# Depthwise convolution of a Conformer block: diagonal taps on three engines, or Toeplitz blocks loaded by DMA

## The edit

The convolution's taps on TensorE become Toeplitz blocks. 64 features times two token phases (even, odd) fill the 128 rows; one 128 by 128 block, made on the host, holds the taps of one delay for both phases, so a matmul over 128 columns does the work of two taps (bar the edges) for 64 features. The blocks are loaded by DMA into a ring of four (10 or 12 delays, 0.66 or 0.79 MB each, 16 loads). TensorE covers 19 taps of blocks 0 to 4 and 23 of blocks 5 to 7; VectorE does the other 12 or 8 and four strided adds; GpSimd does no taps, and no longer splits the second halves of the `conv_in` weights, which VectorE does. ScalarE copies the gated input into the two phases instead of making diagonals. The layer norm is taken about a centre: the mean over the first six blocks. Means and variances are summed by a matrix filled with 1/1024, which leaves them in every row. Padding keeps every activation tile that TensorE reads 192 bytes from the weight ring modulo 512; by the declared widths only `conv_act` of them moves.

```diff
-CONV_PE_LAST = 20
-CONV_PE, CONV_POOL = 12, 4
+CONV_DELAYS = [10] * 5 + [12] * 3
+CONV_WIDTH = max(CONV_DELAYS) * P
+CONV_PE = 2 * min(CONV_DELAYS) - 1
+CONV_RING = 4
+CONV_MOST = 6
-POOL_SHARE = ("w_in", "wkv_x", "conv_in")
+POOL_SHARE = ("w_in", "wkv_x")
+        sb("conv_align", 16, F32, conf_scope)
         conv_act = Operand("conv_act", KT, conf_scope)
...
+            def load_toeplitz(b):
+                if b == 0:
+                    kept(sp, "down0", 3)
+                if b >= CONV_RING:
+                    sp.wait_ge(S["conv_pe"], b - CONV_RING + 1)
+                s = b % CONV_RING
+                width = CONV_DELAYS[b // 2] * P
+                sp.dma_start(toep_ring[s][:, 0:width], dram["conv_toep"][b][:, 0:width]).then_inc(S[f"toep{s}_in"], 16)
...
             def convolve(k):
-                for i in range(n_pe):
-                    pe.wait_ge(S["conv_diag"], TAPS_BEFORE[k] + i + 1)
-                    m = mm(bank[:, 0:T], ring[:, i * P:(i + 1) * P], u[:, k, i:i + T], i == 0, i == n_pe - 1)
-                m.then_inc(S["conv_pe"], 1)
+                pe.wait_ge(S["conv_phases"], k + 1)
+                if k >= 3:
+                    pe.wait_ge(S["conv_done"], k - 2)
+                delays = CONV_DELAYS[k]
+                for half in range(2):
+                    b = 2 * k + half
+                    toep, out = toep_ring[b % CONV_RING], bank[:, half * P:(half + 1) * P]
+                    pe.wait_ge(S[f"toep{b % CONV_RING}_in"], 16 * (b // CONV_RING + 1))
+                    for d in range(delays):
+                        m = mm(out, toep[:, d * P:(d + 1) * P], phases[:, b, d:d + P], d == 0, d == delays - 1)
+                    m.then_inc(S["conv_pe"], 1)
+
+            def conv_mean(k):
+                pe.wait_ge(S["conv_done"], k + 1)
+                out = banks[4][:, 0:T] if k < CONV_MOST else banks[4][:, T:2 * T]
+                m = mm(out, const("ones_d"), convt[:, k, :], k == 0, k in (CONV_MOST - 1, KT - 1))
...
+            def conv_variance(k):
+                m = mm(banks[2][:, 0:T], const("ones_d"), tiles(squares)[:, k, :], k == 0, k == KT - 1)
...
                 for n in range(8):
                     pair("conv_in", n, unit + n, h, h_ready(4) if n == 0 else None, before.get(n))
-                    if n >= 5 and n % 2 == 1:
-                        conv_sums((n - 5) // 2)
+                    if n >= 3:
+                        conv_mean(n - 3)
                     if n >= 2:
                         convolve(n - 2)
                 convolve(6)
-                conv_sums(2)
+                conv_mean(5)
                 convolve(7)
-                conv_sums(3)
-                pe.wait_ge(S["conv_mean_diag"], 2)
-                spread(banks[3], 0).then_inc(S["conv_mean"], 1)
-                for p in range(KT // 2):
+                for p in range(CONV_MOST // 2):
                     pe.wait_ge(S["conv_squared"], p + 1)
-                    m = ones_sums(banks[2], tiles(squares), 2 * p, p == 0, p == KT // 2 - 1)
-                m.then_inc(S["conv_squares_summed"], 1)
-                pe.wait_ge(S["conv_root_diag"], 2)
-                spread(banks[2], T).then_inc(S["conv_root_spread"], 1)
+                    conv_variance(2 * p)
+                    conv_variance(2 * p + 1)
+                conv_mean(6)
+                pe.wait_ge(S["conv_squared"], CONV_MOST // 2 + 1)
+                conv_variance(6)
+                conv_mean(7)
+                pe.wait_ge(S["conv_squared"], CONV_MOST // 2 + 2)
+                conv_variance(7)
...
+            def conv_add(k):
+                last_step()
+                dve.wait_ge(S["conv_pe"], 2 * k + 2)
+                for half in range(2):
+                    rows = slice(half * HALF, (half + 1) * HALF)
+                    for phase in range(2):
+                        src = banks[5 + k % 3][phase * HALF:(phase + 1) * HALF, half * P:(half + 1) * P]
+                        dst = convt[rows, k, phase:T:2]
+                        m = dve.tensor_tensor(dst, src, dst, ALU.add)
+                m.then_inc(S["conv_done"], 1)
...
             def conv_norm():
...
+                dve.tensor_tensor(tiles(squares)[:, last, :], convt[:, last, :], centre, ALU.subtract).then_inc(S["conv_last_centred"], 1)
                 dve.wait_ge(S["conv_mean"], 1)
+                step.add(dve.tensor_scalar(off, most, 1.0 - KT / CONV_MOST, None, ALU.mult))
+                last_step()
+                step.add(dve.tensor_tensor(off, off, rest, ALU.add))
+                last_step()
+                step.add(dve.tensor_tensor(mean, off, centre, ALU.add))
+                step.add(dve.tensor_tensor(off_sq, off, off, ALU.mult))
+                last_step()
+                dve.wait_ge(S["conv_centred"], CONV_MOST // 2 + 1)
+                subtract(0)
+                subtract(1)
                 dve.wait_ge(S["conv_squares_summed"], 1)
+                dve.scalar_tensor_tensor(out=var, in0=banks[2][:, 0:T], scalar=LN_EPS, in1=off_sq, op0=ALU.add,
+                                         op1=ALU.subtract).then_inc(S["conv_var"], 1)
+                subtract(2)
+                subtract(3)
                 dve.wait_ge(S["conv_root"], 1)
+                step.add(dve.reciprocal(inverse, root))
...
                     conv_in(n)
+                    if n < 7:
+                        low(unit + n + 3)
                     if n >= 2:
                         conv_taps(n - 2)
-                    low(unit + n + 3)
+                        conv_add(n - 2)
...
-            for n in range(8):
-                low_second_half(UNIT_AT["conv_in", n])
-                if n >= 5:
-                    conv_taps(n - 5)
-            for k in range(3, KT):
-                conv_taps(k)
+            conv_centred()
...
+            def conv_phases(k):
+                for half in range(2):
+                    rows = slice(half * HALF, (half + 1) * HALF)
+                    act.wait_ge(S["conv_u"], k + 1)
+                    for phase in range(2):
+                        m = act.activation(phases[phase * HALF:(phase + 1) * HALF, 2 * k + half, U_PAD // 2:],
+                                           u[rows, k, U_PAD + phase:U_PAD + T:2], ACT.Copy)
+                m.then_inc(S["conv_phases"], 1)
```

More of the change, by code:

```diff
@@ L34 @@
 CONV_TAPS = 31
-CONV_PE_LAST = 20
-CONV_PE, CONV_POOL = 12, 4
+CONV_DELAYS = [10] * 5 + [12] * 3
+CONV_WIDTH = max(CONV_DELAYS) * P
+CONV_PE = 2 * min(CONV_DELAYS) - 1
+CONV_BLOCKS = D // HALF
+CONV_RING = 4
+CONV_MOST = 6
 NSA_HEADS, NSA_GROUPS, NSA_DIM = 16, 4, 64
@@ L64 @@
     ("norm_final_g", KT), ("norm_mix_2", 2 * KT), ("norm_ffn_2", 2 * KT), ("conv_b_in", 2 * KT),
-    ("conv_w_dw", CONV_TAPS * KT), ("conv_b_dw", KT), ("ln_g", KT), ("ln_b", KT),
+    ("conv_w_dw", (CONV_TAPS - CONV_PE) * KT), ("conv_b_dw", KT), ("ln_g", KT), ("ln_b", KT),
     ("q_gain", 1), ("k_gain", 3), ("cmp_b1", 2), ("cmp_pos", 2 * CMP_BLOCK), ("b_i", 1), ("b_f", 1),
@@ L76 @@
 C32 = [("ident", P), ("ones", P), ("half_cols", 2), ("rotate", P), ("pick", ML_HEADS * P),
-       ("cmp_seen", NT * CMP_W), ("inv_freq", 1), ("head_rows", NSA_R)]
+       ("cmp_seen", NT * CMP_W), ("inv_freq", 1), ("head_rows", NSA_R), ("ones_d", P)]
 C16 = [("ident16", P), ("distance", 2 * P), ("slopes", ATT_HEADS * P), ("causal", P),
@@ L206 @@
 SIGNALS = """
-vecs_in consts_in positions_in mem_in x0_in x1_in x2_in x3_in slot0_in slot1_in slot2_in slot3_in w1_in stored
+vecs_in consts_in positions_in mem_in x0_in x1_in x2_in x3_in slot0_in slot1_in slot2_in slot3_in w1_in w2_in toep0_in toep1_in toep2_in toep3_in stored
 weights_hi weights_lo weights_lo_pool half_done lin_done lin_read_dve lin_read_act
@@ L218 @@
 twice_gain twice_squared twice_summed twice_inverse twice_root twice_diag twice_spread twice_rows
-conv_gate conv_u conv_diag conv_pe conv_pool conv_out_of conv_done conv_sums conv_mean_diag conv_mean
-conv_centred conv_squared conv_squares_summed conv_inverse conv_root conv_root_diag conv_root_spread
+conv_gate conv_u conv_phases conv_pe conv_done conv_most conv_mean conv_centre conv_last_centred conv_less_mean
+conv_centred conv_squared conv_squares_summed conv_var conv_root
 conv_scaled conv_silu conv_hi conv_lo
@@ L257, in build @@
         c16 = sb("c16", C16_N, BF16)
-        w2 = sb("w2", 2 * P)
         small = sb("small", SMALL)
@@ L264, in build @@
         scale_rows = sb("scale_rows", T)[:, :]
+        sb("align", 24)
         banks = [ctx.enter_context(nc.psum_tensor(f"bank{i}", [P, BANK], F32)) for i in range(8)]
@@ L321, in build @@
         gate_rows = sb("gate_rows", 7 * T, F32, mix_scope)
-        gm2 = sb("gm2", 2 * T, F32, mix_scope)
+        gm_end = sb("gm_end", T, F32, mix_scope)
         G = slice(0, ML_HEADS)
@@ L364, in build @@
         convt = tiles(conv)
+        sb("conv_align", 16, F32, conf_scope)
         conv_act = Operand("conv_act", KT, conf_scope)
-        diag_ring = [sb(f"conv_diag{i}", CONV_PE_LAST * P, F32, conf_scope) for i in range(2)]
```

(161 more changed lines are left out.)

6 lines of the change are left out of this document (removed).

## What the kernel has to compute

```python
u = a * sigmoid(g)                       # a, g: the two halves of h @ w_in + b_in
y[t, c] = b_dw[c] + sum(w_dw[i, c] * u[t - 30 + i, c] for i in range(31))
y = layer_norm(y) * ln_g + ln_b          # over the 1024 features, eps 1e-5
out = silu(y) @ w_out
```

## The kernel as it stood

| what | value |
|---|---|
| median of 3 runs | 1181.46 us (1178.45 to 1184.75) |
| the profiled execution, its time | 1179.83 us |
| its span | 1178.0 us |
| TensorE busy | 1133.4 us (96%) |
| VectorE busy | 792.8 us (67%) |
| ScalarE busy | 570.8 us (48%) |
| GpSimd busy | 157.1 us (13%) |
| mean DMA rate | 148 GB/s, 174.10 MB in all |
| chain that ended last | TensorE 80%, VectorE 15%, ScalarE 2% |

### Profiler output for the unedited kernel

How to read it: one execution, slowest core, us unless ns; L and a number is a source line. 1 busy time by engine, 2 the same in 40 slices (tenths; PEclk the granted TensorE clock), 3 DMA queues, 4 the chain that set the end, 5 groups by cost and what they waited for, 6 DMA issues and landing times.

```text
span 1178.0 us, 21157 instructions
## 1 busy us (share of the span) xinstructions
PE 1133.4 (96%) x8998; PEld 1088.4 (92%) x8998; DVE 792.8 (67%) x1245; ACT 570.8 (48%) x994; POOL 157.1 (13%) x109
## 2 busy tenths in 40 slices
PE   7999999899999999997699999999999999999998
PEld 6889899899999999986699999999998779999998
DVE  4788556848988655999567666564757765766653
ACT  5557345535444455446455444444326655545432
POOL 3334201010000003865110000011000001000000
PEclk9999999999999998998699999998989999999999
DMA  9333334414554564222035553565422002655452
GB/s 360 139 129 120 132 143 163 160 71 169 196 209 158 172 214 172 73 72 75 33 108 211 183 200 128 196 240 213 146 103 107 2 1 108 215 187 196 130 193 84
DMA packets 27311, 174.10 MB, mean 148 GB/s; under 512 B 3024, under 2 KB 3536, under 8 KB 11088
## 3 DMA queue, kind: packets, MB, share of 16 engines
q1 hardware_dynamic: 26928, 168.55, 40.3%
q10 hardware_dynamic: 288, 4.19, 0.9%
HBM read 171.68 MB, written 1.05 MB: 147 GB/s over the span
## 4 chain that ended last, share of the span: by engine, by line
PE 80%; DVE 15%; ACT 2%; issue 1%; DMA 1%; SPq 0%; ACTq 0%; DVEq 0%
PE bank L480 79%; DVE conv L1434 5%; DVE low_ring L1087 3%; PE bank L899 1%; DMA w<-in_cmp_w 1%; DVE nsa_small L1604 1%; ACT high_ring L1894 1%; DVE mqk L1181 1%; DVE nsa_w L1630 0%; DVE u L1454 0%; ACT nsa_w L2167 0%; DVE kc L1228 0%; DVE conv L1437 0%; DVE norm_diag L1112 0%; DVE x L1422 0%
## 5 line engine op out<-in xcount | busy, mean ns | idle before, releaser
L1894 ACT ACTIVATE high_ring<-raw_ring 128x1024 fp32r<-128x1024 f32 (+2 forms) x346 | 318.8, 969 | 377.6 <-PE bank L480 373.6
L480 PE MATMUL bank<-h_hi,high_ring 128*128 128x256 f32 (+1 forms) x1584 | 448.5, 283 | 8.1 <-DVE h_lo L1107 8.1
L480 PE MATMUL bank<-h_lo,high_ring 128*128 128x256 f32 (+1 forms) x1584 | 444.4, 281 | 0.0
L480 PE MATMUL bank<-h_hi,low_ring 128*128 128x256 f32 (+1 forms) x1584 | 444.1, 280 | 0.0
L1087 DVE TENSOR_TENSOR low_ring<-raw_ring,high_ring 128x1024 fp32r<-128x1024 f32 (+3 forms) x319 | 352.6, 1144 | 118.5 <-ACT high_ring L1894 118.3
L480 PEld LDWEIGHTS bank<-h_hi,high_ring 128*128 128x128 f32 (+1 forms) x1584 | 302.3, 191 | 10.3 <-issue 7.1
L480 PEld LDWEIGHTS bank<-h_lo,high_ring 128*128 128x128 f32 (+1 forms) x1584 | 302.6, 191 | 0.5 <-issue 0.2
L480 PEld LDWEIGHTS bank<-h_hi,low_ring 128*128 128x128 f32 (+1 forms) x1584 | 302.6, 191 | 0.3
L480 PE MATMUL bank<-hidden_hi,high_ring 128*128 128x256 f32 x528 | 145.7, 276 | 0.0
L480 PE MATMUL bank<-hidden_lo,high_ring 128*128 128x256 f32 x528 | 145.7, 276 | 0.0
L480 PE MATMUL bank<-hidden_hi,low_ring 128*128 128x256 f32 x528 | 145.7, 276 | 0.0
(11 more groups left out here) (297 smaller groups left out, 1642.3 us busy)
## 6 DMA issues: line engine op xcount, KB each, us to landing
raw_ring<-in_ffn_in SPq DMA_DIRECT2D x44, 1024.0 KB, 4.8
raw_ring<-in_w_up SPq DMA_DIRECT2D x22, 1024.0 KB, 4.8
raw_ring<-in_ffn_out SPq DMA_DIRECT2D x32, 704.0 KB, 4.0
raw_ring<-in_w_in SPq DMA_DIRECT2D x11, 1024.0 KB, 8.0
raw_ring<-in_w_down SPq DMA_DIRECT2D x16, 704.0 KB, 4.1
raw_ring<-in_nsa_in SPq DMA_DIRECT2D x10, 1024.0 KB, 7.0
raw_ring<-in_wkv_x SPq DMA_DIRECT2D x8, 1024.0 KB, 4.8
raw_ring<-in_conv_in SPq DMA_DIRECT2D x8, 1024.0 KB, 4.9
```

Source lines behind the costliest of these rows:

```text
L480: return pe.matmul(out, lhs, rhs, start=start, stop=stop, skip_group_check=True)
L1894: act.activation(hi[:, ks, :], raw[:, ks, :], ACT.Copy).then_inc(S["weights_hi"], 1)
```

## A guess before measuring

It took VectorE to pace the Conformer stage; 13 us from the stage, 7 behind the last add and 1 at the output projection's start sum to 21 us less: 1160 us, range 1149 to 1173.

## On the chip

Change in run time: -1.1%.

The changed kernel took 1165.03 us (median of 4 runs, 1157.47 to 1173.70) against 1180.21 us before (4 runs): a ratio of 0.9886, 95% interval 0.9842 to 0.9930 (the two medians alone give 0.9871). Its four times stand in two groups, 1157.5 and 1157.7, then 1172.4 and 1173.7. So the change is faster beyond both intervals, by 1.1% in the first comparison and 2.5% in the second. The profiled execution took 1157.47 us, its span is 1155.4 us; the one before had 1178.0 us.

What follows compares the result with a forecast made beforehand.

Steps and rivals of the forecast that it cites:

- VectorE paces this stage: Between about 465 and 585 us VectorE sets the pace, busy 19.29 of 20 us; TensorE, full at first, has slack later.
- each multiply-add gets shorter: VectorE's 76 remaining multiply-adds, without GpSimd's taps beside them: from 636 ns to an estimated 0.55 us, 6.5 us less.
- 13 us for the stage: Conformer stage: 13 us less in all, with about 12.5 us less net work on VectorE.
- the multiply-adds: VectorE in the stage: 20 of 96 gone, 12.7 us less, and the 76 left shorter, another 6.5 us.
- the adds: VectorE in the stage: four strided adds per block for two plain ones, perhaps 1 us more in all.
- The weight halves that VectorE took over: GpSimd's halves of the weight split, five inside the stage at 1.14 us: 5.7 us more on VectorE.
- Its price for the Toeplitz matmuls: TensorE's taps in the stage: 344 half-wide records at 119 to 132 ns, 41 to 45 us, against 53.4 us before.
- the sums for the mean: TensorE in the stage: eight matmuls for the mean add some 4 us.
- The way in which the time could have ended slower: Half-wide records still cost 238 ns: taps 82 us, TensorE paces the stage, 29 us longer, about 1192 us; slower 0.05.
- the layer norm: Behind the last add, to the first output projection: 17.4 us becomes an estimated 10.5 us, 7 us less.
- the start of the output projection: 24.93 us for 185 matmuls, where 113 ns each would give 20.9; may return 1 us.
- nothing there changes much: Outside the stage TensorE streams one matmul per 113 ns (1,282 in 145 us), and little was to change.

Runs made afterwards that it cites:

- the second: Changed kernel with no edit, run again beside the kernel before on one chip: 1151.87 us (6 runs) against 1181.64 us (11 runs), ratio 0.9749.

## Review

### Why the prediction came out on the right side, and where its terms missed

The main cause of the measured gain is VectorE's work in the Conformer stage: from the last tile of h to the first output projection the time fell from 136.7 to 109.0 us, 27.7 us less (24.5 of them behind the first gate tile), and most of it is VectorE's taps: its multiply-adds went from 96 at 636 ns (61.0 us) to 76 at 513 ns (39.0 us). Three kernels that each put one part back took longer from the first gate tile to the projection: by 10.8 us with twenty taps back on VectorE, by 7.9 us with GpSimd's taps beside it, by 3.5 us with the old layer norm. No run put two parts back together.

The prediction said that VectorE paces this stage. That held. With nine and eleven Toeplitz delays per block, so that VectorE did 104 taps as before (84 in the changed kernel), the stretch grew by 12.3 us (10.8 behind the first gate tile) although TensorE had 20 matmuls fewer, and TensorE's wait for VectorE's adds went from 3.4 to 14.3 us. In the changed kernel TensorE is close behind: it is busy for 80.7 of the 85.0 us from the first gate tile to the last add.

It said that each multiply-add gets shorter once GpSimd runs no taps beside it, to an estimated 0.55 us. The mechanism held; the size was too cautious, 513 ns. With GpSimd's old taps of six blocks put back, into a tile that nobody read, the mean rose to 593 ns and the stretch by 6.3 us (7.9 behind the first gate tile). The Trainium skill, in "SBUF — State Buffer", section "Who interferes with whom", gives VectorE and GpSimd a shared pair of ports, held by one of them for a whole instruction; an add with two inputs in SBUF is a case of it. The traces agree: 636 and 593 ns beside GpSimd's taps, 513 without them. What makes the 43 ns between the first two is not shown; no run put back GpSimd's taps of the last two blocks or its weight halves.

It gave 13 us for the stage from the first gate tile to the last add; the trace has 17.5 (102.5 to 85.0 us). The mis-sized terms are the multiply-adds (22.0 us less, where 19.2 were counted) and the adds, now four strided ones per block: 9.3 us as against 9.2, where 1 us more was counted. The gating multiplications, which were not counted, became 1.3 us shorter. The weight halves that VectorE took over cost it 3.4 us there (14 at 16.5 us against 11 at 13.1), not 5.7, since the last unit's split moved behind the norm.

It had no term for the part ahead of the first gate tile, which came 3.2 us sooner after the last tile of h. Before, TensorE was idle there for 1.4 us, waiting for two small matrices that took VectorE 2.59 us beside GpSimd's split of a weight half, and 0.48 us once GpSimd did no such half. The rest goes with the mean granted clock, 0.80 before and 0.88 after, and is not shown to be a gain of the change: with Toeplitz blocks this part took between 12.0 us (at 1.00) and 15.4 us (at 0.78). ScalarE's twelve diagonals of 3.60 us are gone from it as well, but no trace shows that TensorE waited for them.

Its price for the Toeplitz matmuls, 119 to 132 ns a record, was close: 115 ns (344 in 39.6 us); the sums for the mean took 5.2 us, not 4. The way in which the time could have ended slower, 238 ns a record because the weight load sets the rate, is out. (Its 29 us on top of 1160 make 1189, not the 1192 that was written; nothing else rests on it.)

For the layer norm it gave 7 us, and the gap behind the last add did fall from 17.4 to 10.4 us. But that is not what the norm is worth. With the old norm put back under the Toeplitz blocks, the stretch was only 3.6 us longer (3.5 behind the first gate tile): the old norm saves 3.8 us in front of the last add, where the new one has GpSimd centring beside VectorE (two adds at 1.39 us; 2.1 us over all multiply-adds) and sums on TensorE, whose share was not separated.

It gave 1 us for the start of the output projection, then at a low clock. 178 matmuls took 23.37 us after the change and 187 took 24.93 before, 131 against 133 ns each: a third of a microsecond.

In sum the stretch became 27.7 us shorter, where the forecast had 20 for it and 1 behind it. In the profiled executions the span fell by 22.6 us: 27.7 less in the stretch, 4.2 more ahead of it (where one feed-forward stretch ran at a lower rate, see below) and 0.9 more behind. That the first median came out at 1165.03 us, near the 1160 forecast, is therefore in part luck: two misses of opposite sign. The step that failed on the other side is "nothing there changes much", said of the rest of the kernel. Each feed-forward stretch runs at 444 or at 427 matmuls in 50 us, at the same granted clock, and one at the lower rate costs about 7 us (two executions of the same kernel, 1155.4 and 1162.3 us of span, differ in just that). The trace before has all three at the higher rate, the profiled one after has one at the lower. A second set of runs gave 1151.87 us, 0.9749 of before (0.9713 to 0.9785). That the two runs near 1173 us had lower rates throughout would fit, but they left no trace, and it isn't shown.

In the feed-forward stretches the change's paddings are no gain over the kernel before; they keep its place. Without them the kernel took 1191.02 us (1190.00 to 1192.10), 1.0093 of before: in the one trace every feed-forward stretch ran at 419 in 50 us, and the whole gain of the stage was lost.

### What to carry to other kernels

Where a vector engine paces a stage, moving taps off it counts twice when the engine that shared them with it falls silent too; price both, and test the neighbour alone by letting it work into a tile that nobody reads. A shorter gap behind the last step is worth only what its work doesn't take back in front of it: undo that part alone. When widths of constant tables change, look where the tiles that TensorE reads land, and compare matmuls per microsecond in a stretch that the change doesn't touch before reading a difference of a per cent. Start the comparison of a stage behind the point where the granted clock settles: here the part ahead of the first gate tile took 12.0 to 15.4 us with the same work.

### What the runs showed of the hardware

TensorE, never idle and at a granted clock of 1.00 throughout, streamed the same fp32r matmuls (128 by 128 weights, 256 columns) at three rates: 112.6, 117.1 and 119.3 ns. With the activations 192 bytes past the weight rings modulo 512 either of the first two came, and held for a whole feed-forward stretch; at 96 bytes all three stretches of the one trace had the third. What sets one rate or the other at 192 bytes is open, as is whether some other place always gives the first. The output projection, whose activations moved from 128 to 192 bytes, did 102 matmuls in 12 us before (595 to 607 us); of the six traces with the paddings four did 108 or 109 and two 104 or 105, so there too one place gives more than one rate. No run moved that tile alone.

The Trainium skill, in "TensorE: Matmul & The Clock Gate", section "Step-by-step: what each phase is for", says that loading the next weights takes no SBUF read bandwidth from the running matmul, as each has a port of its own. No run here tests that alone. The run without the paddings shows that the place of the tiles matters, by up to 6% (119.3 against 112.6 ns), but it does not tell whether the weight load's reads, the matmul's own or those of another engine cost the difference.

Between 100 and 180 us, a stretch that the change doesn't touch but for addresses, the trace before has 594 matmuls, the six traces with the paddings 610 to 612, and the one without them 581, at mean granted clocks of 0.98, 1.00 and 0.98. So the clock differs there as well as the place, and the two were not separated.
